# A hybrid attention layer on eight cores: x prepared further ahead, joint query and key normalisation, deeper rings

**Profiler page.** The page is one execution under the profiler, slowest core; times in us unless marked ns, Lnnn a source line. Parts: engine busy times, 40 slices in busy tenths (PEclk is TensorE's granted clock), DMA queues, the critical chain, the costliest instruction groups (busy, mean ns, idle before and its releaser), DMA issues.

```text
span 1193.0 us, 17086 instructions; the slowest of 8 cores (1184.2 to 1193.0 us)
## 1 busy us (share of the span) xinstructions
PE 995.4 (83%) x5704; PEld 470.7 (39%) x5810; DVE 376.5 (32%) x648; ACT 369.6 (31%) x626; POOL 272.4 (23%) x411
## 2 busy tenths in 40 slices
PE   2565678996999977658767875999999999999998
PEld 1233434443455433223333332444444444444443
DVE  1223323564444432245554531121122112112211
ACT  2344443764666644313332222110011011101110
POOL 1335444884222321232212342100000000000000
PEclk9878888997999988878887987999999999999999
DMA  8636300602332392462324599911200210020002
GB/s 189 157 101 141 90 18 19 180 2 49 77 73 71 79 165 56 92 186 91 124 90 123 183 185 212 179 25 71 71 1 1 81 61 1 1 107 36 1 8 98
DMA packets 46068, 104.14 MB, mean 87 GB/s; under 512 B 5280, under 2 KB 21152, under 8 KB 45216
## 3 DMA queue, kind: packets, MB, share of 16 engines
q1 hardware_dynamic: 35040, 69.88, 18.1%
q0 software_dynamic: 10944, 33.17, 16.8%
HBM read 108.36 MB, written 27.83 MB: 114 GB/s over the span
## 4 chain that ended last, share of the span: by engine, by line
PE 66%; issue 9%; POOL 7%; DMA 7%; DVE 6%; ACT 5%; DVEq 0%; SPq 0%; POOLq 0%; ACTq 0%; another core or an unknown queue 0%
PE ps L1193 13%; PE ps L1196 13%; PE ps L1221 13%; PE ps L752 9%; PE ps L391 5%; POOL rstd L436 5%; PE ps L1040 3%; DMA xt<-xe 3%; DMA gl<-gts 2%; PE ps L1002 2%; PE ps L1007 2%; ACT PRb L797 2%; DVE hb L360 2%; PE ps L370 1%; PE ps L650 1%
## 5 line engine op out<-in xcount | busy, mean ns | idle before, releaser
L1193 PE MATMUL ps<-hT,WGU 128*128 128x512 bf16 x689 | 166.5, 382 | 14.7 <-DVE xt L1048 13.9
L1196 PE MATMUL ps<-hT,WGU 128*128 128x512 bf16 x691 | 165.7, 380 | 0.7
L1201 ACT ACTIVATE sgb<-ps 128x512 f32<-128x512 f32 x88 | 52.5, 597 | 362.1 <-PE ps L1196 362.1
L1221 PE MATMUL ps<-WD,uT 128*128 128x512 bf16 x690 | 151.9, 379 | 0.7
L1205 DVE TENSOR_TENSOR uT<-ps,sgb 128x512 bf16<-128x512 f32 x88 | 60.9, 692 | 247.4 <-ACT sgb L1201 247.4
L752 PE MATMUL ps<-hT,wgr 128*128 128x512 bf16 x484 | 126.2, 403 | 6.3 <-DMA wgr<-w_gt 3.8
L1193 PEld LDWEIGHTS ps<-hT,WGU 128*128 128x128 bf16 x704 | 69.1, 98 | 97.9 <-issue 16.0
L436 POOL TENSOR_TENSOR rstd<-rstd,mhalf 128x8 f32<-128x8 f32 (+1 forms) x70 | 101.1, 1444 | 11.0 <-POOL rstd L432 1.0
L1196 PEld LDWEIGHTS ps<-hT,WGU 128*128 128x128 bf16 x704 | 69.1, 98 | 83.8 <-issue 1.3
L1221 PEld LDWEIGHTS ps<-WD,uT 128*128 128x128 bf16 x704 | 68.8, 98 | 83.1
L370 PE MATMUL ps<-ident,hb 128*128 128x128 bf16 x160 | 17.4, 275 | 77.8 <-DVE hb L360 76.6
(11 more groups left out here) (103 smaller groups left out, 1112.8 us busy)
## 6 DMA issues: line engine op xcount, KB each, us to landing
xt<-xe SPq DMA_DIRECT2D x36, 512.0 KB, 4.6
WGU<-w_gu POOLq DMA_DIRECT2D x22, 512.0 KB, 19.0
gts<-sg SPq DMA_DIRECT2D x64, 128.0 KB, 1.8
gl<-gts SPq DMA_DIRECT2D x32, 256.0 KB, 3.3
out<-xt SPq DMA_DIRECT2D x16, 512.0 KB, 2.7
x2t<-out SPq DMA_DIRECT2D x16, 512.0 KB, 3.3
out<-x2t SPq DMA_DIRECT2D x16, 512.0 KB, 2.6
WD<-w_dn POOLq DMA_DIRECT2D x22, 256.0 KB, 21.7
```

The lines of the kernel that those rows point to most:

```text
L1193: PE.matmul(pG, lhsT=WGU[j][:, 0, c, :], rhs=hT[:, c, u * 512:(u + 1) * 512], start=(c == 0), stop=(c == 7))
L1196: ins = PE.matmul(pU, lhsT=WGU[j][:, 1, c, :], rhs=hT[:, c, u * 512:(u + 1) * 512], start=(c == 0), stop=(c == 7))
L1201: tsl = ev_silu.inc(ACT.activation(out=sgb[s][:], in_=pG, func=AF.Silu))
L1221: ins = PE.matmul(pD[:, c * 512:(c + 1) * 512], lhsT=uT[j][:, i * 128:(i + 1) * 128], rhs=WD[j][:, c * 512:(c + 1) * 512], start=(j == 0), ...
```

**Starting point.**

| What | Value |
|---|---|
| Time, median of 3 (lowest to highest) | 1194.68 us (1194.02 to 1194.79) |
| The profiled execution: its time / its span | 1194.05 / 1193.0 us |
| Spans of the eight cores | 1184.2 to 1193.0 us |
| Granted TensorE clock, mean of each core | 0.921 to 0.927 of full speed |
| PE busy | 995.4 us, 83% of the span |
| DVE / ACT / POOL busy | 376.5 / 369.6 / 272.4 us |
| Chain that ended last | PE 66%, issue 9%, POOL 7%, DMA 7%, DVE 6%, ACT 5% |

**Computes.**

```python
h  = rms_norm(x, norm_mix)                       # x: (2, 8192, 1024)
q_a, k_a, v_a, q_b, k_b, v_b, g_a, g_b = split(h @ w_in)   # 512 512 512 512 128 128 1024 1024
q_a, k_a = rms_norm(q_a per head of 64), rms_norm(k_a ...)
o_a = neighbourhood_attention(q_a, k_a, v_a, rpb_a)        # 8 heads, window 8 x 16 in a 128 x 64 grid
q_b, k_b = rms_norm(q_b ...), rms_norm(k_b ...)
o_b = sliding_window_attention(q_b, k_b, v_b, sink, t5)    # 8 heads, 2 key heads, +-128 tokens
y = sigmoid(g_a) * (o_a @ w_branch_a) + sigmoid(g_b) * (o_b @ w_branch_b)
x = x + y @ w_out
h = rms_norm(x, norm_ffn)
x = x + (silu(h @ w_gate) * (h @ w_up)) @ w_down           # hidden 2816
```

**Patch.** It prepares x further ahead (statistics four tiles, scaling three, transposes two), copies hT on VectorE instead of ScalarE, and projects values one tile ahead of keys. The keys of both attentions (640 columns) and the queries of both (1024 columns) are squared, reduced, raised to -0.5, scaled and transposed together, with eps folded in as a 65th element of the sum and the factor 1/64 in the query scale. The first attention runs by column block, with two buffers of values in place of four. The value products of the second attention are made once for a tile, from six PTb buffers (three before). There are six gate buffers (three), four xt2 (three); weights of the branch stage are loaded during the first attention and w_gu at other places. The memory layout changes throughout.

```diff
-    x_stat(0); x_stat(1); x_scale(0); x_tr(0)      # then one tile ahead of the groups (x_advance)
+    for e in range(NE):
+        if e + 2 < NE:
+            x_tr(e + 2)
+        if e + 4 < NE:
+            x_stat(e + 4)
+        if e + 1 < NE:
+            v_group(e + 1)
+        if len(kq) == 2:
+            k_turn(kq.pop(0))
+        if kq:
+            normalize(kq[-1])
+        if e + 3 < NE:
+            x_scale(e + 3)
+        if e + 6 < NE:
+            x_load(e + 6)
+        kq.append(k_group(e))
@@ x_tr
-        W("act", tt_)
-        tok_hT[e] = ev_a6.inc(ACT.activation(out=dst[:, :, c0:c0 + 128],
-                                             in_=pT.rearrange("p (a t) -> p a t", a=8), func=AF.Copy))
+        W("dve", tt_)
+        tok_hT[e] = ev_a6.inc(DVE.tensor_copy(out=dst[:, :, c0:c0 + 128], in_=pT.rearrange("p (a t) -> p a t", a=8)))
@@ square (of a pair of banks)
-        tp = ev_p.inc(POOL.tensor_scalar(out=rstd[s4][:, 0:nh], in0=ssq[s4][:, 0:nh],
-                                         scalar1=1.0 / 64, scalar2=EPS, op0=ALU.mult, op1=ALU.add))
+        r["rstd"] = ev_p.inc(POOL.tensor_tensor(out=rstd[s3][:, 0:nh], in0=ssq[s3][:, 0:nh], in1=mhalf[:, 0:nh],
+                                                op=ALU.pow))
+    def k_group(e):
+        bk = 1 + 2 * (e % 2)
+        tg = project(e, "kA", bank(bk))
+        if w == 640:
+            tg = project(e, "kvB", bank(bk + 1)[:, 0:256])
+    def q_group(tt):
+        bk = 2 * (tt % 3)
+        project(tt + 2, "qA", bank(bk))
+        tg = project(tt + 2, "qB", bank(bk + 1))
@@ first attention
-    unitsA = [(hh, cb, kt) for hh in range(2) for cb in (0, 3, 1, 2) for kt in range(10)]
+    unitsA = [(hh, cb, kt) for cb in CBS for hh in range(2) for kt in range(10)]
+        if n in (23, 43):
+            va_free[0 if n == 23 else 1] = (ev_pv, ev_pv.n)
+            va_load(2 if n == 23 else 3)
+        if n >= 8 and n % 4 == 0 and n < 40:
+            issue_wy((n - 8) // 4)
+        if n in (48, 60):
+            issue_gu(0 if n == 48 else 1)
@@ second attention
-        for k in [x for x in bq["pv"] if x + 2 <= n]:
-            rec = emit_PVB(k, bo)
+        if n % 3 == 1 and n >= 4:
+            bq["ot"].append(emit_PVB(n // 3 - 1, bo))
@@ between the gates and the branch stage
-    issue_gu(0)
-    issue_gu(1)
-    W("pool", sg_free)
-    for j in range(2, 6):
-        issue_gu(j)
+    W("sp", end_A)
+    x2_load(0)
+    for k in range(6):
         gl_load(k)
@@ branch stage
-        i = k % 3
+        i = k % 6
-        b = t_ % 3
+        b = t_ % 4
-                for j in range(6, 9):
-                    issue_gu(j)
+        if 37 <= i < 51 and i % 2 == 1:
+            issue_gu(2 + (i - 37) // 2)
         if s == ("Y", 3, 7):
             W("pool", tok_ylast)
-            for j in range(9, 21):
+            for j in range(9, 12):
                 issue_gu(j)
-            W("pool", tok_yT[(3, 7)])
-            issue_gu(21)
+        if i > 55 and 12 + (i - 56) < 20:
+            issue_gu(12 + (i - 56))
+    W("pool", yT_free[0])
+    for j in range(20, 22):
+        issue_gu(j)
```

More of the change, by code:

```diff
@@ L166, in build_program @@
     tabBsb = at("tabBsb", [128, 3, 1024], BF16, 74848)
[L167 to L172, removed]
+    ZA = 80992
+    tabAsb = at("tabAsb", [128, 6 * HS], BF16, ZA)
+    KAT = at("KAT", [128, 4, NE * 128], BF16, ZA + 15360)
+    Z1 = ZA + 35840
+    CB = TOTAL - 5088
     gvec = at("gvec", [128, D], F32, CB)
@@ L191, in build_program @@
[L191 to L244, removed]
+    mhalf = at("mhalf", [128, 16], F32, SM + 128)
+    ssqx = at("ssqx", [128, NE], F32, SM + 192)
@@ new lines, in build_program @@
+    rsx = at("rsx", [128, NE], F32, SM + 288)
+    ssq2 = at("ssq2", [128, NT], F32, SM + 384)
+    rs2 = at("rs2", [128, NT], F32, SM + 448)
+    vms = at("vms", [128, NE], F32, SM + 512)
+    rdenA = [at("rdenA%d" % i, [128, 4], F32, SM + 608 + 32 * i) for i in range(2)]
+    rdenB = at("rdenB", [128, 8], F32, SM + 672)
+    assert SM + 704 <= TOTAL
+    Wsb = {"vA": at("WvA", [128, 8, 512], BF16, Z1), "kA": at("WkA", [128, 8, 512], BF16, Z1 + 8192),
+           "kvB": at("WkvB", [128, 8, 256], BF16, Z1 + 16384)}
@@ new lines, in build_program @@
+    xt = [at("xt%d" % i, [128, D], F32, Z1 + 20480 + 4096 * i) for i in range(4)]
+    hTh = at("hTh", [128, 8, 512], BF16, Z1 + 36864)
+    hb = [at("hb%d" % i, [128, D], BF16, Z1 + 45056 + 2048 * i) for i in range(3)]
+    vst = [at("vst%d" % i, [128, 8, 65], BF16, Z1 + 51200 + 1056 * i) for i in range(3)]
+    ZQ = Z1 + 54368
+    Wsb["qA"] = at("WqA", [128, 8, 512], BF16, ZQ)
+    Wsb["qB"] = at("WqB", [128, 8, 512], BF16, ZQ + 8192)
+    ZS = ZQ + 16384
+    sq = [at("sq%d" % i, [128, 16, 65], F32, ZS + 4160 * i) for i in range(2)]
@@ new lines, in build_program @@
+    qn = [at("qn%d" % i, [128, 1024], BF16, ZS + 8320 + 2048 * i) for i in range(3)]
+    TAIL = ZS + 16384
+    ssq = [at("ssq%d" % i, [128, 16], F32, TAIL + 64 * i) for i in range(3)]
+    rstd = [at("rstd%d" % i, [128, 16], F32, TAIL + 192 + 64 * i) for i in range(3)]
+    identf = at("identf", [128, 128], F32, TAIL + 384)
+    assert TAIL + 384 + 512 <= CB
+    VA = [at("VA%d" % i, [128, 10, 520], BF16, Z1 + 10400 * i) for i in range(2)]
+    PT = [at("PT%d" % i, [128, 4, 320], BF16, Z1 + 20800 + 2560 * i) for i in range(6)]
@@ new lines, in build_program @@
+    PR = [at("PR%d" % i, [128, 768], BF16, Z1 + 36160 + 1536 * i) for i in range(3)]
+    ot = [at("ot%d" % i, [128, 256], BF16, Z1 + 40768 + 512 * i) for i in range(2)]
+    ZG = Z1 + 42080
+    wgr = [at("wgr%d" % i, [128, 8, 128], BF16, ZG + 2048 * i) for i in range(4)]
+    assert ZG + 8192 + 4096 <= ZQ
+    th = [at("th%d" % i, [128, 512], F32, ZQ + 2048 * i) for i in range(3)]
+    sg = [at("sg%d" % i, [128, 512], BF16, ZQ + 6144 + 1024 * i) for i in range(3)]
+    wy_at = [ZQ + 10240 + 2048 * i for i in range(3)] + [ZS + 2048 * i for i in range(5)]
@@ new lines, in build_program @@
+    WY = [at("WY%d" % i, [128, 8, 128], BF16, wy_at[i]) for i in range(8)]
+    ZB = ZA
+    PTb = [at("PTb%d" % i, [128, 1024], BF16, ZB + 2048 * i) for i in range(6)]
+    PRb = [at("PRb%d" % i, [128, 1024], BF16, ZB + 12288 + 2048 * i) for i in range(2)]
+    otb = [at("otb%d" % i, [128, 512], BF16, ZB + 16384 + 1024 * i) for i in range(2)]
+    ZO = ZB + 18432
+    Wout = at("Wout", [128, 8, D], BF16, ZO)
+    ZY = ZO + 16384
+    yT = [at("yT%d" % i, [128, 8, 512], BF16, ZY + 8192 * i) for i in range(2)]
@@ new lines, in build_program @@
+    ZX = ZY + 16384
+    xt2 = [at("xt2_%d" % i, [128, D], F32, ZX + 4096 * i) for i in range(4)]
+    ZH = ZX + 16384
+    h2b = [at("h2b%d" % i, [128, D], BF16, ZH + 2048 * i) for i in range(2)]
+    junk2 = at("junk2", [128, D], BF16, ZH + 4096)
+    ZL = ZH + 6144
+    assert ZL + 4096 <= ZG, (ZL, ZG)
+    t1s = [at("t1s%d" % i, [128, 512], F32, ZG + 2048 * i) for i in range(2)]
+    t2s = [at("t2s%d" % i, [128, 512], F32, ZG + 4096 + 2048 * i) for i in range(2)]
+    gl_at = [ZL, ZL + 2048] + [ZQ + 2048 * i for i in range(4)]
@@ L245, in build_program @@
+    gl = [at("gl%d" % i, [128, 1024], BF16, gl_at[i]) for i in range(6)]
+    gu_at = [ZG + 8192, ZS + 10240 + 2048]
+    gu_at += [65536 + 4096 * i for i in range(3)] + [ZB + 4096 * i for i in range(4)]
+    gu_at += [4096 * i for i in range(8)] + [ZQ + 10240, ZS, ZS + 4096] + [ZY, ZY + 4096]
     WGU = [at("WGU%d" % j, [128, 2, 8, 128], BF16, gu_at[j]) for j in range(NFC)]
-    u_at = [WA + 1024 * i for i in range(19)] + [FREE + 8192 + 1024 * i for i in range(1)] + [77824, 78848]
+    u_at = [ZG + 1024 * i for i in range(8)] + [ZQ + 1024 * i for i in range(10)]
@@ L247, in build_program @@
+    u_at += [ZL + 1024 * i for i in range(4)]
     uT = [at("uT%d" % j, [128, 512], BF16, u_at[j]) for j in range(NFC)]
-    sgb = [at("sgb%d" % i, [128, 512], F32, WQ + 2048 * i) for i in range(2)]
-    x2t = [at("x2t%d" % i, [128, D], F32, X2B + 4096 * i) for i in range(2)]
-    d_at = [OUTB + 2048 * i for i in range(16)] + [X2B + 8192, X2B + 10240, H2B, H2B + 2048, CB, CB + 2048]
+    sgb = [at("sgb%d" % i, [128, 512], F32, x) for i, x in enumerate([ZB + 16384, 65536 + 12288])]
+    x2t = [at("x2t%d" % i, [128, D], F32, ZX + 4096 * i) for i in range(2)]
@@ L251, in build_program @@
+    d_at = [ZO + 2048 * i for i in range(8)] + [ZY + 8192 + 2048 * i for i in range(4)]
+    d_at += [ZS + 8192] + [ZX + 8192 + 2048 * i for i in range(4)] + [ZH + 2048 * i for i in range(3)]
+    d_at += [CB, CB + 2048]
     WD = [at("WD%d" % j, [128, D], BF16, d_at[j]) for j in range(NFC)]
@@ L281, in x_load @@
         tok_x[e] = EV("xld%d" % b).inc(SP.dma_start(out=xt[b][:], in_=xe[e * 128:(e + 1) * 128, :]), dma=True)
-    for e in range(2):
-        x_load(e)
+    x_load(0)
     tok_gvec = EV("gv").inc(SP.dma_start(out=gvec[:], in_=gmix.partition_broadcast(128)), dma=True)
+    x_load(1)
+    tok_vms = EV("vms").inc(SP.dma_start(out=vms[:], in_=vmask), dma=True)
     for e in range(2, 4):
         x_load(e)
```

(269 more changed lines are left out.)

213 lines of the change are left out of this document (59 added, 154 removed).

**Outcome.** The kernel now needs 9.0% less time.

The changed kernel takes 1086.61 us (median of 4; 1084.41 to 1088.24) against 1194.35 us before. The ratio is 0.910, 95% interval 0.9079 to 0.912: 107.7 us less.

A forecast was written before the change was run, and what follows sets the result against it. Bounds: TensorE waiting for prepared x, GpSimd and PE in the queries, and DMA loads and stores. Terms 45 + 10 + 25 + 12 = 92 us take 1195 to 1103 us, 8 in 10 within 1070 to 1135.

The forecast's parts named there:

- x prepared further ahead: Projection stage: preparing x three to four tiles ahead lets it run at TensorE's pace; 45 us off.
- The query part: Queries: one 16-column power on GpSimd replaces two of eight, so the part falls to TensorE's own time; 10 us off.
- Gate loads: Two 13.8 us loads of stored gates: fewer w_gu blocks fetched before them and six gate buffers; 25 us off, 3 left.
- The store and load at the end of the branch stage: Store of x and the load behind it, 13.7 and 11.7 us: a fourth buffer starts both earlier; 12 us off.
- The crowding: End of the branch stage: w_gu blocks still crowd the store and load of x, limiting the gain to 12 us.
- Value products of the second attention by whole tiles and the deeper ring: Second attention: whole-tile value products and more PTb buffers move little, 0 to 5 us.
- two terms that failed to come: The query part, 10 us off, and the store and load at the end of the branch stage, 12 us off.

**Why the total was forecast well and its parts were not.**

The main causes of the 108 us less: TensorE no longer waits for prepared x, and no longer waits behind every output transpose of the second attention. Scaling x one step before its transposes, alone in the old kernel, took about 51 us off; this is the largest part. Making the value products of the second attention slot by slot again in the new kernel put 30.8 us back. Moving six w_gu transfers alone took 18.6 us off the old kernel, and undoing three rings of buffers cost 7.5. These four add up to 108; since they were made on different kernels, the agreement is no proof that each share is exact.

- x prepared further ahead, forecast 45 us. Right: the first query product starts 48.6 us earlier, and the lead alone gave 51. But the terms behind it were other ones. The forecast took 50 us off the transposes' wait for the scaling; it fell by only 35 (76.6 to 41.4), and TensorE's whole idle time in this part by 30.6. The rest is the clock: TensorE was busy 18.1 us less with the same products (128.5 to 110.5), as the granted clock of the part rose from 0.85 to 0.95. Two loads of x, 16.9 and 18.1 us long, took a part back, at most the 9 us that TensorE was free beside them. They stand where the query weights and the tables are in flight (DMA share 0.94); that these slow them was read, not tried.
- The query part, forecast 10 us from cheaper powers on GpSimd. Wrong: 75.8 to 75.6 us on the slowest cores, and 2.7 more in the median of the eight. GpSimd's busy 70.9 of 86 us was taken for the bound. But TensorE already ran at its own pace: from the first to the last query product it took 64.4 us before and 65.8 after, about 4.1 us for each of 16 tiles, of which the sixteen products take 3.45 at full clock and the transposes most of the rest (0.45 to 0.61). The cheaper powers bought nothing. The joint keys have not been shown to bring any time either: the lead alone, with separate normalisations, reaches the queries at the same time (161.8 against 161.1 us).
- Gate loads, forecast 25 us. Right in kind, a little large: with only the w_gu transfers moved that were issued just before them, the two 13.8 us loads vanish and 18.6 us are gained with the ring of three.
- The store and load at the end of the branch stage, forecast 12 us. Wrong: 13.7 and 11.7 us became 14.2 and 11.4 on the slowest core. By the program a fourth buffer starts a load earlier only if the store of the tile four back is done, and w_gu blocks were still issued one a step beside it. Holding the last w_gu blocks back until the last x had landed took a further 20.2 us off the changed kernel. The crowding was named in the forecast, and what it left was underrated.
- Value products of the second attention by whole tiles and the deeper ring, forecast 0 to 5 us. This step failed: with the slot order put back alone, the changed kernel took 1117.4 us, 30.8 more. The waits were in the profile before: in the 79 us of the second attention's first half, TensorE waited 12.1 us before the output transposes and 6.8 us behind them. Each is short (about 1.5 and 0.9 us a tile, with eight tiles), and the forecast did not add them up. In the changed kernel the first is 9.0 us and the second gone, and about as much again came from the clock, which rose from 0.86 to 0.94.

So it was partly luck that the total (1103 forecast, 1086.6 measured) lay within the range: two terms that failed to come, 22 us together, were outweighed by one that was not foreseen.

The Trainium skill bears on two of these. The Trainium skill, in "TensorE: Matmul & The Clock Gate", Part 1: The HAM clock gate, says that the engine runs at 2.4 GHz when it has been busy and at 1.2 GHz after idling. By this, the trace agrees: with x prepared one tile ahead, eight products took 3.57 us at a granted clock of 0.50 behind TensorE's idle time, and 1.73 us at 1.00 in the changed kernel. In "DMA: Bandwidth & Descriptors", Queues, rings and completion order, the Trainium skill says that each DMA engine takes turns, packet by packet, between the queues it has work for. With it the two runs that held w_gu back agree: stores and loads on one queue sped up when the other queue's transfers were moved (two gate loads of 13.8 us left the chain in one, a store of 14.2 and a load of 11.4 us in the other).

**What to carry to other kernels.**

Add up the short waits of a stage before calling a reordering small, above all those of an in-order engine that meets a bank which another has yet to empty; put other ready work there. An idle gap of TensorE cost twice here, once itself and once in the lower clock: in the preparation of x, 30.6 us of idle time went and 18.1 us of busy time with them. So a forecast from idle time alone can be too low. And bulk prefetches are worth placing by which short transfers on the chain they run beside: moving them gave 18.6 and 20.2 us with no buffer added.

**What the runs showed that was not expected.**

- The same value and key work, tile by tile, costs 87.5 us more with x one tile ahead than with three to four; in the old grouping one step of lead was worth about 51.
- The power on GpSimd grows with its columns, 549 ns for 1, 1644 for 8, 1961 for 10 and 2899 for 16, so joining two halves saves little.
- VectorE copies a tile of hT out of PSUM in 685 ns, where ScalarE took 1025.
- With w_gu moved out of the way, the old kernel with three gate buffers reaches its first output product 25 to 26 us after the last gate product, the changed kernel with six in 28 to 29.
